# Throwaway TensorE products in five waits of a two-block transformer kernel

**Profiler page.** One profiled execution on the slowest core, in us unless ns is written; L12 is line 12 of the kernel. 1 busy time (PEld: TensorE's weight loads), 2 busy tenths in 40 slices (PEclk: granted clock), 3 DMA queues, 4 the chain that ended last, 5 costly groups with the idle time before them and its releaser, 6 DMA issues.

```text
span 1454.1 us, 19719 instructions
## 1 busy us (share of the span) xinstructions
PE 1381.8 (95%) x6923; PEld 1113.5 (77%) x6923; DVE 890.4 (61%) x1274; ACT 398.3 (27%) x757; POOL 837.8 (58%) x651
## 2 busy tenths in 40 slices
PE   6899989989699999999999999999799999999998
PEld 4577768878388888888877888777588888888887
DVE  4575597763666666673118799645775888887000
ACT  3531224322422222211003202355423333332000
POOL 1232534426476666667765777533357777777664
PEclk8899999989899999999999999999999999999999
DMA  9356322112133333345332233221133333333332
GB/s 354 129 188 199 78 56 60 59 44 73 29 87 101 91 97 101 94 132 165 100 103 73 81 94 87 73 59 44 29 102 87 89 99 101 90 97 94 91 94 83
DMA packets 224459, 142.05 MB, mean 98 GB/s; under 512 B 5611, under 2 KB 211088, under 8 KB 224400
## 3 DMA queue, kind: packets, MB, share of 16 engines
q1 hardware_dynamic: 221333, 136.45, 31.3%
q10 hardware_dynamic: 3067, 4.78, 1.0%
HBM read 139.12 MB, written 2.10 MB: 97 GB/s over the span
## 4 chain that ended last, share of the span: by engine, by line
PE 84%; DVE 7%; issue 4%; ACT 2%; POOL 2%; DMA 0%; POOLq 0%; SPq 0%; DVEq 0%; ACTq 0%
PE ps L553 25%; PE ps L554 24%; PE ps L555 24%; PE ps L845 2%; DVE norm_acc L1698 1%; POOL w_lo L516 1%; PE ps L1088 1%; PE ps L1104 1%; PE ps L1117 1%; DVE SS L1991 1%; ACT h_hi L1198 1%; PE ps L639 1%; DVE xT L2162 1%; POOL w_hi L513 1%; PE ps L607 1%
## 5 line engine op out<-in xcount | busy, mean ns | idle before, releaser
L516 POOL TENSOR_TENSOR w_lo<-raw,w_hi 128x1024 fp32r<-128x1024 f32 x213 | 535.4, 2514 | 17.8
L553 PE MATMUL ps<-h_hi,w_hi 128*128 128x512 f32 x1064 | 426.4, 401 | 11.9 <-DVE h_lo L1719 7.0
L555 PE MATMUL ps<-h_hi,w_lo 128*128 128x512 f32 x1064 | 418.5, 393 | 0.0
L554 PE MATMUL ps<-h_lo,w_hi 128*128 128x512 f32 x1064 | 418.4, 393 | 0.0
L512 POOL TENSOR_TENSOR w_hi<-raw,cst 128x16 fp32r<-128x16 f32 x213 | 63.9, 300 | 569.0 <-PE ps L555 496.6
L553 PEld LDWEIGHTS ps<-h_hi,w_hi 128*128 128x128 f32 x1064 | 201.9, 190 | 64.2 <-issue 17.2
L555 PEld LDWEIGHTS ps<-h_hi,w_lo 128*128 128x128 f32 x1064 | 201.9, 190 | 43.5
L513 POOL TENSOR_SCALAR w_hi<-raw 128x1008 fp32r<-128x1008 f32 x213 | 232.7, 1093 | 0.0
L554 PEld LDWEIGHTS ps<-h_lo,w_hi 128*128 128x128 f32 x1064 | 202.2, 190 | 39.8
L2080 DVE SCALAR_TENSOR_TENSOR f_acc<-ps,par,f_acc 128x441 f32<-128x441 f32 (+2 forms) x176 | 122.3, 695 | 50.2 <-ACT f_acc L1198 27.9
L553 PE MATMUL ps<-f_hi,w_hi 128*128 128x512 f32 x352 | 138.4, 393 | 0.5 <-POOL w_lo L516 0.5
(11 more groups left out here) (301 smaller groups left out, 1918.1 us busy)
## 6 DMA issues: line engine op xcount, KB each, us to landing
raw<-in_w_up SPq DMA_DIRECT2D x88, 512.0 KB, 3.7
raw<-in_w_in SPq DMA_DIRECT2D x59, 512.0 KB, 3.8
raw<-in_w_down SPq DMA_DIRECT2D x32, 512.0 KB, 3.7
ada_first<-in_w_ada SPq DMA_DIRECT2D x8, 1024.0 KB, 10.2
raw<-in_w_out SPq DMA_DIRECT2D x16, 512.0 KB, 3.6
v_tok<-in_w_ada SPq DMA_DIRECT2D x14, 512.0 KB, 6.3
raw<-in_w_down SPq DMA_DIRECT2D x16, 384.0 KB, 3.3
ada<-in_w_ada SPq DMA_DIRECT2D x10, 512.0 KB, 4.6
```

The source lines that it names most:

```text
L516: pool.tensor_tensor(w_lo[:, slot % 2, :], raw[:, slot, :], w_hi[:, slot % 2, :].bitcast(F32), ALU.subtract).then_inc(S("lo_split"), 1)
L553: nc.tensor.matmul(dst, lhs_hi, rhs_hi, start=first, stop=False)
L554: nc.tensor.matmul(dst, lhs_hi, rhs_lo, start=False, stop=False)
L555: return nc.tensor.matmul(dst, lhs_lo, rhs_hi, start=False, stop=last)
```

**Timings so far.**

| what | value |
|---|---|
| median of 3 runs | 1455.43 us (1454.14 to 1461.17) |
| profiled execution: its own time, and its span | 1455.9 us, 1454.1 us |
| TensorE products, busy | 1381.8 us, 95% of the span |
| weight loads / VectorE / ScalarE / GpSimd, busy | 77% / 61% / 27% / 58% |
| chain that ended last, TensorE's share | 84% (VectorE 7%, issue 4%) |
| mean granted TensorE clock | 0.975 |
| granted clock, 15:30 / 30:45 us (opening) | 0.77 / 0.68 |
| granted clock, 180:195 us (first recurrence level) | 0.89 |
| granted clock, 360:375 / 375:390 / 390:405 us (second norm) | 0.83 / 0.84 / 0.87 |
| granted clock, 750:765 / 765:780 us (third norm) | 0.80 / 0.97 |
| granted clock, 915:930 us (first attention step) | 1.00 |

**Task.**

```python
def first_block(x, c, ctx, ...):
    hc = modulate(rmsnorm(ctx, g_pre_mix), csh1, csc1)          # 256 context tokens
    s_f, s_b = gla_final_state(...), gla_final_state(...)       # both directions
    hx = modulate(rmsnorm(x, g_pre_mix), sh1, sc1)              # first norm
    yx = token_mixers(hx @ w_in, s_f, s_b, ...)                 # chunked gated recurrence, short conv
    x = x + gt1 * rmsnorm(yx @ w_out, g_post_mix)
    hx = modulate(rmsnorm(x, g_pre_ffn), sh2, sc2)              # second norm
    return x + gt2 * rmsnorm(conv_ffn(hx, ..., w_up, w_cf, b_cf, w_down), g_post_ffn)

def second_block(x, ...):
    h = rmsnorm_2(x, attn_norm)                                 # third norm
    z = h @ w_in
    a = pool_mixer(z[..., :o1], w_pool, pool_scale)
    b = swa_sink_attention(q, k, v, sinks)                      # 4 blocks of 128, 16 heads
    x = x + (g_pool * a + g_attn * b) @ w_out
    h = rmsnorm_2(x, ffn_norm)
    return x + (silu(gate) * val) @ w_down                      # gate, val: causal conv of h @ w_up
```

**Change tried.** A helper issues plain-f32 products of the identity with the first 512 columns of the constants into a PSUM bank that nothing reads before it is written again. It is called in five places: eight passes before the turning of the context's third group in the opening; two before the first recurrence level and four behind it; in the second norm one behind each of the first seven products and eight behind the last; five behind the spreading of the third norm, after a wait for the fourth copied tile; three before the first turning of probabilities in attention.

```diff
+        def keep_busy(n, bank):
+
+            for _ in range(n):
+                nc.tensor.matmul(ps[:, bank, :], const("ident", P), cst[:, 0:T], start=True, stop=True)
+
         def sum_tiles(k, bank_free):
...
                     .then_inc(S("norm_ss" if m == KT - 1 else "square_used"), 1)
+                keep_busy(1 if m < KT - 1 else 8, 0)
...
         def turn_inputs(ns):
...
                     pe.wait_ge(S("ctx_loaded"), 16)
+                if n == 12:
+                    keep_busy(8, 0)
                 if n >= 12:
                     pe.wait_ge(S("ctx_turned"), n - 11)
...
+        keep_busy(2, 6)
         for c in range(CHUNKS):
             for n in range(LV):
                 level(c, n)
+                if c == n == 0:
+                    keep_busy(4, 6)
                 if c < CHUNKS - 1:
                     branch(c + 1, n)
...
         spread(4, T, "rinv_ready")
+        pe.wait_ge(S("mo_copied"), 4)
+        keep_busy(5, 1)
...
             if s + 1 < STEPS:
                 scores(s + 1)
+            if s == 0:
+                keep_busy(3, 6)
             turn_probs(s)
```

**Forecast.** TensorE was taken to set the end, busy 95% of the span with 84% of the chain of waits. Terms 4.6 + 0.4 - 0.5 + 0.8 - 0.4 + 0.5 = +5.4 us gave 1460.5 us, range 1453 to 1464.5.

**Outcome.** Slower: a run takes 0.61% more time than it did.

| | before | after |
|---|---|---|
| median, lowest to highest of 10 runs each | 1455.55 us (1451.56 to 1461.17) | 1464.35 us (1461.79 to 1466.64) |
| ratio, 95% interval | | 1.0061 (1.0046 to 1.0076) |
| profiled execution: its own time, span | 1455.9 us, 1454.1 us | 1464.38 us, 1462.6 us |
| mean granted clock in it | 0.975 | 0.984 |

A forecast was written before the change was run, and what follows sets the result against it.

The forecast's parts named there:

- the likeliest outcome: Whole kernel: time within 0.5% of before, chance 0.69, against 0.25 slower and 0.06 faster.
- The largest term: Second norm: seven passes between the eight products stretch 10.12 us to 14.7 us, +4.6 us ahead of the reciprocal and h.
- the term of the opening: Opening: eight passes, 7.0 us against 5.78 us idle; faster work behind mostly swallowed by later waits for hc_lo, -0.5 us.
- The eight passes behind the sum: Second norm, behind the last product: passes take 7.0 us against 6.59 us idle, +0.4 us; faster products give nothing back.
- The first recurrence level: Recurrence: two passes push the level about 1.2 us, four outlast a 2.27 us wait, 1.6 won back, +0.8 us.
- The third norm: Third norm: five passes, 4.3 us, in a 3.25 us wait; eight low-clock products win 1.5 us, -0.4 us.
- The attention step: Attention: three passes, 2.6 us, in a 2.03 us wait where the clock is already 1.00, +0.5 us.
- The strongest way that I gave to the other side: Second norm: passes hide behind the residual on VectorE and GpSimd, low-clock stretches vanish; some 5 us back, ending at 1450 us.

The follow-up runs named there:

- the last two experiments: Against the kernel before: only the opening's eight passes, 1457.71 us against 1454.95; only the first recurrence level's six passes, 1457.19 us against 1454.95.

**Why the prediction held in its direction and in part missed its terms.**

I forecast 1460.5 us, slightly slower, with a range of 1453 to 1464.5, as likeliest within half a per cent. Measured were 1464.35 us, 0.6% slower. The direction held; the range held by 0.15 us, which is luck; the likeliest outcome, within half a per cent, did not come. The loss was 8.8 us where the sum of the terms was 5.4 us. The largest term was right in its mechanism and a little small. The places outside the second norm, which together stood in the sum at next to nothing, cost some 4 us more than that, and the term of the opening had the wrong sign.

**The main cause: the seven passes in the sum of squares of the second norm.** There eight products sum the squares over the partitions, and everything behind the norm hangs on the last one. I reckoned that one pass behind each of the first seven would stretch the sum from 10.1 to 14.7 us, +4.6 us. It went to 15.6 us in the changed kernel, +5.5. With these seven passes alone the sum took 15.5 us and the kernel 1463.08 us against 1456.11. Taken out of the whole change, they gave back 4.2 us. So their share is 4.2 to 7.0 us by the times and 5.4 to 5.5 us by the traces. The mechanism was right and the term 0.9 us too small: I had let one product and one pass run at half clock, but the low stretch lasted almost through the next product too (1.78 us instead of 1.02). Behind the norm nothing was given back, as forecast: TensorE again waits for the low part of h, 0.81 us at the end of the block.

**The eight passes behind the sum: forecast +0.4 us, found 0.** They take 7.0 us in a wait of 6.6 us, yet the first product with h began as long after the sum as before, to within 0.01 us. Alone they left the time where it was (ratio 0.9989, 0.9969 to 1.0009). They did raise the granted clock from 0.87 to 1.00 in the 15 us around, and all of that turned into longer waits for the low part of h.

**The opening: forecast -0.5 us, the sign was wrong.** Alone, its eight passes made the kernel 2.8 us slower (-0.4 to +4.4). I counted the faster products behind them and not what faster products run into: a new wait of 1.42 us for ScalarE's rows, behind which the clock fell at products that had run at full clock before. In the changed kernel the clock of the 15 us up to 45 went from 0.68 to 1.00, that of the next 15 from 0.98 to 0.77.

**The first recurrence level: forecast +0.8 us, found +0.7** in the traces of all four kernels that have its six passes (+2.0 at the first branch product, -1.3 behind it). With these passes alone the kernel took 2.2 us more, with an interval of -1.3 to +4.5, which says no more.

**The third norm: forecast -0.4 us, found -0.8 in the changed kernel and +0.9 in the two others that have its passes.** The five passes fit when the spreading ahead of them runs at full clock, as it did in the changed kernel (1.14 us). In the two others the clock had fallen during it (1.78 and 1.94 us) and the passes themselves ran in part at half speed. The four experiments without these passes moved there by 0.0, +0.1, +1.6 and +3.2 us, so these traces can't settle a term of 0.4 us. **The attention step: forecast +0.5 us, found +0.5** in all three kernels that have its three passes; the clock there was full already, so nothing could come back.

Together the four places outside the second norm were forecast at +0.4 us and cost 5.2 us (+2.3 to +8.4) with all passes of the second norm left out, and 4.0 us (+2.3 to +7.1) with only the seven left out. The opening is the largest known part, some 2 us by the traces and 2.8 us by its time. The rest of the gap is not settled: steps of 1.5 to 2.4 us from a low clock at other places (799 us, 930 us, 1037 us) come in kernels with and without passes near them, and single traces can't say how often each kernel has them. The strongest way that I gave to the other side, that the passes hide behind the residual on the other engines, did not come: the residual was not what most of the sum waited for. Before, TensorE ran the eight products without a gap in 10.12 us, and what their starts leave open between the last five is 0.5 us in all, where seven passes need 6.85.

**What to carry to other kernels.**

Here throwaway products were free only in one unbroken wait about as long as they are, which ended on another engine (7.0 us of passes in 6.6 us). Between products that follow each other almost without a wait, each pass of 0.86 us (1.7 us at low clock) is added to the path, less what little wait there is and what a better clock gives back (6.85 us of passes cost 5.5 us here). Read the wait from the starts of the products on TensorE itself: here four of the eight squares waited for a product, and only two for the residual. Ask next what the faster products behind would reach: if it is another engine's pace, a better clock was worth nothing here, and it opened a new wait behind which the clock fell again. Judge such a change by the time, not by the mean clock.

**What the runs showed of the hardware.**

- The spread of the kernel before from run to run (1450.08 to 1462.58 us in 31 runs) goes with its mean granted clock. The three fastest of these had 0.978 to 0.980 and 1450.08 to 1452.17 us, the three slowest 0.968 to 0.971 and 1461.35 to 1462.58 us. A straight line through these and the 23 runs beside the last two experiments, 54 in all, falls by 0.87 us for each 0.001 of clock. By that line the changed kernel's mean of 0.983 would be worth about 7 us, an estimate a little beyond the clocks that the line rests on; yet the kernel was 8.8 us slower. Part of the mean was raised where no time hung on it: the eight passes behind the sum raised it around the second norm and the time stayed.
- The same instructions meet the low clock at different places in different executions: the stretch at 795 to 799 us (+1.6 us) is missing in the profiled run before and present in five of the seven others, two of which have no pass within 400 us ahead of it. The Trainium skill, "TensorE: Matmul & The Clock Gate", section What's actually happening, says of how much work meets the low clock at the start of a kernel that "it's run-variable". Of the clock of the whole kernel the runs show the same, with clocks of 0.968 to 0.980 for one and the same kernel.
- A plain-f32 product of 128 x 512 costs 0.86 us of TensorE at full clock and 1.7 us at half; an fp32r product of that size follows the one before it after 0.23 us (0.43 at half). A filler in plain f32 is thus a coarse one.
